# The state-space mixer's preparation moved from VectorE's program to GpSimd's

### Which function is being tuned?

```python
for l in range(DEPTH):
    u = x * (1.0 + scale[:, 0]) + shift[:, 0]
    y = _swiglu(u, ffn_w13[l, 0], ffn_w2[l, 0])      # first FFN, D_FF = 2816
    ...
    y = _hybrid_mixer(u, ...)                        # holds _s5_glu
    ...
def _s5_glu(u, lam_re, lam_im, log_step, b_re, b_im, c_re, c_im, d_skip, glu_w, glu_b):
    ...
    dt = jnp.exp(log_step.astype(f32))[:, None]
    mag = jnp.exp(lr * dt)
    a_re, a_im = mag * jnp.cos(li * dt), mag * jnp.sin(li * dt)
    den = lr * lr + li * li
    kap_re = ((a_re - 1.0) * lr + a_im * li) / den
    kap_im = (a_im * lr - (a_re - 1.0) * li) / den
    bb_re = kap_re[..., None] * br - kap_im[..., None] * bi
    bb_im = kap_re[..., None] * bi + kap_im[..., None] * br
    ...
    _, _, s_re, s_im = lax.associative_scan(_complex_affine_combine, (a_re_t, a_im_t, bu_re, bu_im), axis=1)
```

### Which lines change?

The 27 small operations and the 42 table operations of each layer are written into GpSimd's program ahead of `powers(l, 0)`, in one run, gated by the parameters and by ScalarE's results. Each of the three fused multiply-adds of the angle reduction becomes a multiply and an add. The reciprocal and the two products with it stay on VectorE and move to the head of `b_blocks`; the semaphore counts follow.

```diff
@@ -93,6 +93,7 @@
 HT = T // 2
 TABLE_STEPS = (1, 2, 4, 8, 16, 32, 64)
 ROT_STEPS = 6 * len(TABLE_STEPS)
+S5_STEPS = 23
 Z_ORDER = ("ud0", "cq", "ud1", "qi", "qb0", "kk", "t0", "qb1", "t1", "ka", "qa0", "qk0", "qk1", "qk2", "qk3", "qa1",
            "oc0", "oc1", "v0", "v1")
 ZN = {name: n for n, name in enumerate(Z_ORDER)}
...
-                pe.wait_ge(sem("b_blk_ready"), l * 4 + 4)
+                pe.wait_ge(sem("b_blk_ready"), l * 7 + 7)
...
-                step = [0]
-                STEPS = 24
-
-                def s5(ins):
-
-                    ins.then_inc(sem("s5_step"), 1)
-                    step[0] += 1
-                    v.wait_ge(sem("s5_step"), l * STEPS + step[0])
-
-                lr, li = prm[:, R_LR:R_LR + 8], prm[:, R_LI:R_LI + 8]
-
-                def s5_angles():
-
-                    v.wait_ge(sem("prm_ready"), l + 1)
-                    v.wait_ge(sem("dt_ready"), l + 1)
-                    v.tensor_tensor(S5["lrdt"], lr, S5["dt"], ALU.mult).then_inc(sem("lrdt_ready"), 1)
-                    s5(v.tensor_tensor(S5["th"], li, S5["dt"], ALU.mult))
-
-                    s5(v.tensor_scalar(S5["n"], S5["th"], INV_2PI, MAGIC, ALU.mult, ALU.add))
-                    s5(v.tensor_scalar(S5["n"], S5["n"], MAGIC, None, ALU.subtract))
-                    s5(v.scalar_tensor_tensor(S5["r"], S5["n"], -TWO_PI_1, S5["th"], ALU.mult, ALU.add))
-                    s5(v.scalar_tensor_tensor(S5["r"], S5["n"], -TWO_PI_2, S5["r"], ALU.mult, ALU.add))
-                    s5(v.scalar_tensor_tensor(S5["r"], S5["n"], -TWO_PI_3, S5["r"], ALU.mult, ALU.add))
-                    v.tensor_scalar(S5["r0"], S5["r"], PI_BELOW, -PI_BELOW, ALU.min, ALU.max).then_inc(sem("angle_ready"), 1)
-
...
                 def b_blocks():
 
                     v.wait_ge(sem("params_loaded"), (l + 1) * 16 * PARAM_DMAS)
+                    v.wait_ge(sem("s5_step"), (l + 1) * S5_STEPS)
+                    v.reciprocal(S5["rden"], S5["den"]).then_inc(sem("b_blk_ready"), 1)
+                    v.wait_ge(sem("b_blk_ready"), l * 7 + 1)
+                    v.tensor_tensor(S5["k_re"], S5["k1"], S5["rden"], ALU.mult)
+                    v.tensor_tensor(S5["k_im"], S5["k3"], S5["rden"], ALU.mult).then_inc(sem("b_blk_ready"), 1)
+                    v.wait_ge(sem("b_blk_ready"), l * 7 + 2)
                     kre = S5["k_re"].unsqueeze(2).to_broadcast([P, 8, 16])
                     kim = S5["k_im"].unsqueeze(2).to_broadcast([P, 8, 16])
                     bt = [t.rearrange("p (i c) -> p i c", c=16) for t in (sc[:, 0:P], sc[:, P:2 * P], sc[:, 2 * P:3 * P], tokv[:, 0, 0:P])]
                     v.tensor_tensor(bt[0], b_raw[:, 0, :, :], kre, ALU.mult)
                     v.tensor_tensor(bt[1], b_raw[:, 1, :, :], kim, ALU.mult)
                     v.tensor_tensor(bt[2], b_raw[:, 1, :, :], kre, ALU.mult)
-                    s5(v.tensor_tensor(bt[3], b_raw[:, 0, :, :], kim, ALU.mult))
+                    v.tensor_tensor(bt[3], b_raw[:, 0, :, :], kim, ALU.mult).then_inc(sem("b_blk_ready"), 1)
+                    v.wait_ge(sem("b_blk_ready"), l * 7 + 3)
                     for two_ in range(2):
                         ph = slice(64 * two_, 64 * two_ + 64)
                         v.tensor_tensor(b_blk[ph, 0, :, 16 * two_:16 * two_ + 16], bt[0][ph], bt[1][ph], ALU.subtract
...
-                def table_ops(k, ops):
...
-                steps = lambda *ks: tuple((k, range(6)) for k in ks)
-                TABLE_AT = ({3: steps(0, 1), 4: steps(2, 3), 5: steps(4), 6: steps(5), 7: ((6, range(0, 3)),), 8: ((6, range(3, 6)),)},
-                            {5: steps(0, 1, 2, 3, 4), 6: steps(5, 6)})[l]
-
                 for c in range(CHUNKS - 1):
                     ffn_chunk(l, 0, c)
                     if l and c < 4:
                         residual(l - 1, 2, c)
-                    if c == 3:
-                        s5_poles()
-                    for k, ops in TABLE_AT.get(c, ()):
-                        table_ops(k, ops)
-                    if c == 4:
-                        s5_inverse()
-                    if c == 5:
-                        s5_gains()
                     if c == 9:
                         c_blocks()
                         b_blocks()
@@ -1422,15 +1341,12 @@
                     if c == 1:
                         v.wait_ge(sem("prm_turned"), l + 1)
                         v.tensor_copy(prm[:, :], PS[:, 7, 0:ROWS]).then_inc(sem("prm_ready"), 1)
-                    if c == 2:
-                        s5_angles()
 
...
+                step = [0]
+
+                def s5(ins):
+
+                    ins.then_inc(sem("s5_step"), 1)
+                    step[0] += 1
+                    g.wait_ge(sem("s5_step"), l * S5_STEPS + step[0])
+
+                lr, li = prm[:, R_LR:R_LR + 8], prm[:, R_LI:R_LI + 8]
+
+                def s5_angles():
+
+                    g.wait_ge(sem("prm_ready"), l + 1)
+                    g.wait_ge(sem("dt_ready"), l + 1)
+                    g.tensor_tensor(S5["lrdt"], lr, S5["dt"], ALU.mult).then_inc(sem("lrdt_ready"), 1)
+                    s5(g.tensor_tensor(S5["th"], li, S5["dt"], ALU.mult))
+
+                    s5(g.tensor_scalar(S5["n"], S5["th"], INV_2PI, MAGIC, ALU.mult, ALU.add))
+                    s5(g.tensor_scalar(S5["n"], S5["n"], MAGIC, None, ALU.subtract))
+                    s5(g.tensor_scalar(S5["t1"], S5["n"], -TWO_PI_1, 0.0, ALU.mult, ALU.add))
+                    s5(g.tensor_tensor(S5["r"], S5["t1"], S5["th"], ALU.add))
+                    s5(g.tensor_scalar(S5["t1"], S5["n"], -TWO_PI_2, 0.0, ALU.mult, ALU.add))
+                    s5(g.tensor_tensor(S5["r"], S5["t1"], S5["r"], ALU.add))
+                    s5(g.tensor_scalar(S5["t1"], S5["n"], -TWO_PI_3, 0.0, ALU.mult, ALU.add))
+                    s5(g.tensor_tensor(S5["r"], S5["t1"], S5["r"], ALU.add))
+                    g.tensor_scalar(S5["r0"], S5["r"], PI_BELOW, -PI_BELOW, ALU.min, ALU.max).then_inc(sem("angle_ready"), 1)
+
+                def s5_poles():
+
+                    g.wait_ge(sem("sin_ready"), l + 1)
+                    s5(g.tensor_tensor(S5["sh2"], S5["sinh"], S5["sinh"], ALU.mult))
+                    s5(g.tensor_scalar(S5["cos"], S5["sh2"], -2.0, 1.0, ALU.mult, ALU.add))
+
+                    g.tensor_copy(cos_t[:, :, 1:2], S5["cos"].unsqueeze(2)).then_inc(sem("rot_start"), 1)
+                    g.tensor_copy(sin_t[:, :, 1:2], S5["sin"].unsqueeze(2)).then_inc(sem("rot_start"), 1)
+                    s5(g.tensor_tensor(S5["a_re"], S5["rho"], S5["cos"], ALU.mult))
+                    s5(g.tensor_tensor(S5["a_im"], S5["rho"], S5["sin"], ALU.mult))
+                    s5(g.tensor_scalar(S5["am1"], S5["a_re"], 1.0, None, ALU.subtract))
+
+                def s5_inverse():
+
+                    s5(g.tensor_tensor(S5["t1"], lr, lr, ALU.mult))
+                    s5(g.tensor_tensor(S5["t2"], li, li, ALU.mult))
+                    s5(g.tensor_tensor(S5["den"], S5["t1"], S5["t2"], ALU.add))
+                    s5(g.tensor_tensor(S5["k1"], S5["am1"], lr, ALU.mult))
+                    s5(g.tensor_tensor(S5["k2"], S5["a_im"], li, ALU.mult))
+
+                def s5_gains():
+
+                    s5(g.tensor_tensor(S5["k1"], S5["k1"], S5["k2"], ALU.add))
+                    s5(g.tensor_tensor(S5["k3"], S5["a_im"], lr, ALU.mult))
+                    s5(g.tensor_tensor(S5["k4"], S5["am1"], li, ALU.mult))
+                    s5(g.tensor_tensor(S5["k3"], S5["k3"], S5["k4"], ALU.subtract))
+
+                def table_ops(k, ops):
+
+                    m = TABLE_STEPS[k]
+                    lo, hi = slice(1, 1 + m), slice(m + 1, 2 * m + 1)
+                    t4 = [rot_flat[:, 512 * q:512 * q + 8 * m].rearrange("p (i n) -> p i n", i=8) for q in range(4)]
+                    cm = cos_t[:, :, m:m + 1].to_broadcast([P, 8, m])
+                    sm = sin_t[:, :, m:m + 1].to_broadcast([P, 8, m])
+                    at = l * ROT_STEPS + 6 * k
+                    g.wait_ge(sem("rot_start"), l * 2 + 4)
+                    for op in ops:
+                        if op < 4:
+                            if k:
+                                g.wait_ge(sem("rot_step"), at)
+                            src, by = ((cos_t, cm), (sin_t, sm), (sin_t, cm), (cos_t, sm))[op]
+                            g.tensor_tensor(t4[op], src[:, :, lo], by, ALU.mult).then_inc(sem("rot_step"), 1)
+                        elif op == 4:
+                            g.wait_ge(sem("rot_step"), at + 4)
+                            g.tensor_tensor(cos_t[:, :, hi], t4[0], t4[1], ALU.subtract).then_inc(sem("rot_step"), 1)
+                        else:
+                            g.wait_ge(sem("rot_step"), at + 4)
+                            g.tensor_tensor(sin_t[:, :, hi], t4[2], t4[3], ALU.add).then_inc(sem("rot_step"), 1)
+
+                s5_angles()
+                s5_poles()
+                s5_inverse()
+                s5_gains()
+                if l == 0:
```

(6 more changed lines are left out.)

### What did one profiled run look like?

How to read it: one execution, slowest core, us unless ns; L and a number is a source line. 1 busy time by engine, 2 the same in 40 slices (tenths; PEclk the granted TensorE clock), 3 DMA queues, 4 the chain that set the end, 5 groups by cost and what they waited for, 6 DMA issues and landing times.

```text
span 1068.2 us, 17086 instructions
## 1 busy us (share of the span) xinstructions
PE 1011.7 (95%) x6901; PEld 895.3 (84%) x6901; DVE 902.7 (85%) x1519; ACT 425.9 (40%) x583; POOL 35.9 (3%) x56
## 2 busy tenths in 40 slices
PE   1999989999999999999999999999999999999996
PEld 1889989897875699999989989998888559999995
DVE  6789999988979899999889999998797779865564
ACT  0536334422372444344444453341246344344442
POOL 1000000003000000000000000000300000000000
PEclk9999999989999999999999999999899999999999
DMA  9889898972264579999957896997134338655641
GB/s 370 303 307 321 302 308 306 340 185 80 77 231 144 210 273 326 334 321 322 338 200 249 310 313 213 305 334 202 45 125 147 130 110 285 237 180 175 236 158 40
DMA packets 184585, 250.84 MB, mean 235 GB/s; under 512 B 25452, under 2 KB 133296, under 8 KB 183484
## 3 DMA queue, kind: packets, MB, share of 16 engines
q1 hardware_dynamic: 184508, 249.76, 68.4%
HBM read 248.69 MB, written 1.05 MB: 234 GB/s over the span
## 4 chain that ended last, share of the span: by engine, by line
PE 63%; DVE 24%; ACT 4%; DMA 4%; issue 3%; SPq 1%; POOL 0%; POOLq 0%; DVEq 0%; ACTq 0%
PE PS L761 9%; PE PS L643 9%; PE PS L642 9%; PE PS L644 9%; DVE w_in_lo L1169 6%; PE PS L666 5%; PE PS L670 4%; PE PS L669 4%; DVE acc L1101 4%; PE PS L987 2%; PE PS L768 2%; DVE w_out_lo L1174 2%; DMA xn<-in_ada_w_dram 2%; ACT w_in_hi L1821 2%; DVE qk_tanh L1101 1%
## 5 line engine op out<-in xcount | busy, mean ns | idle before, releaser
L642 PE MATMUL PS<-u_hi,w_in_hi 128*128 128x256 f32 x1280 | 352.1, 275 | 0.0
L643 PE MATMUL PS<-u_lo,w_in_hi 128*128 128x256 f32 x1280 | 352.0, 275 | 0.0
L644 PE MATMUL PS<-u_hi,w_in_lo 128*128 128x256 f32 x1280 | 352.0, 275 | 0.0
L642 PEld LDWEIGHTS PS<-u_hi,w_in_hi 128*128 128x128 f32 x1280 | 245.6, 192 | 1.2
L643 PEld LDWEIGHTS PS<-u_lo,w_in_hi 128*128 128x128 f32 x1280 | 245.6, 192 | 1.0
L644 PEld LDWEIGHTS PS<-u_hi,w_in_lo 128*128 128x128 f32 x1280 | 245.8, 192 | 0.0
L1169 DVE TENSOR_TENSOR w_in_lo<-w_in_ring,w_in_hi 128x2048 fp32r<-128x2048 f32 x88 | 201.2, 2288 | 22.4 <-ACT w_in_hi L1821 22.4
L1821 ACT ACTIVATE w_in_hi<-w_in_ring 128x2048 fp32r<-128x2048 f32 x88 | 167.5, 1908 | 5.7 <-DMA w_in_ring<-in_ffn_w_dram 5.5
L1814 ACT ACTIVATE arena<-PS 128x256 f32<-128x256 f32 x88 | 33.9, 385 | 264.5 <-PE PS L644 245.4
L666 PE MATMUL PS<-w_out_hi,h_parts 128*128 128x512 f32 x320 | 127.6, 399 | 12.0 <-DVE h_parts L1163 11.8
L1832 ACT ACTIVATE w_out_hi<-w_out_ring 128x1024 fp32r<-128x1024 f32 x80 | 80.6, 1055 | 125.6 <-PE PS L670 125.6
(11 more groups left out here) (323 smaller groups left out, 1268.7 us busy)
## 6 DMA issues: line engine op xcount, KB each, us to landing
w_in_ring<-in_ffn_w_dram SPq DMA_DIRECT2D x88, 1024.0 KB, 7.8
arena<-in_ada_w_dram SPq DMA_DIRECT2D x30, 2048.0 KB, 8.1
w_out_ring<-in_ffn_w_dram SPq DMA_DIRECT2D x44, 1024.0 KB, 6.7
w_in_ring<-in_w_in_dram SPq DMA_DIRECT2D x6, 1024.0 KB, 7.3
w_in_ring<-in_w_in_dram SPq DMA_DIRECT2D x10, 512.0 KB, 5.1
w_out_ring<-in_w_out_dram SPq DMA_DIRECT2D x4, 1024.0 KB, 8.4
w_in_ring<-in_w_in_dram SPq DMA_DIRECT2D x2, 2048.0 KB, 8.7
w_in_ring<-in_w_out_dram SPq DMA_DIRECT2D x4, 1024.0 KB, 6.1
```

The lines of the kernel that those rows point to most:

```text
L642: pe.matmul(y, hi, u_moving(u_hi, kt), start=(i == 0), stop=False)
L643: pe.matmul(y, hi, u_moving(u_lo, kt), start=False, stop=False)
L644: mm = pe.matmul(y, lo[:, kt, half, :], u_moving(u_hi, kt), start=False, stop=(i == KT - 1))
```

### How fast was the old version?

| | before |
|---|---|
| time, median of 3 runs (lowest, highest) | 1070.08 us (1068.72, 1070.69) |
| the profiled execution: its time; its span | 1070.92 us; 1068.2 us |
| PE busy | 1011.7 us (95%) |
| DVE busy | 902.7 us (85%) |
| ACT busy | 425.9 us (40%) |
| POOL busy | 35.9 us (3%) |
| mean granted TensorE clock, share of full speed | 0.989 |
| chain that ended last, share of span | PE 63%, DVE 24%, ACT 4%, DMA 4%, issue 3% |
| preparation on DVE, layer 0, sum of its 7 stretches in the timeline | 15.9 us |
| preparation on DVE, layer 1, sum of its 5 stretches | 16.1 us |
| PE waits for `h_parts` of DVE, 80 to 226 us (layer 0) | 5.5 us in 9 waits |
| the same, 565 to 742 us (layer 1) | 2.5 us in 4 waits |

### Did it help?

The kernel needs nearly the same time, 0.39% less.

| | before | after |
|---|---|---|
| time, median (lowest, highest) | 1070.46 us (1066.34, 1073.90), 20 runs | 1066.55 us (1063.75, 1071.96), 20 runs |
| ratio to before, 95% interval | | 0.9961 (0.9948 to 0.9973) |
| the profiled execution: its time; its span | 1070.92 us; 1068.2 us | 1071.96 us; 1070.1 us |
| VectorE busy; GpSimd busy | 902.7; 35.9 us | 889.9; 143.9 us |
| layer 0, chunks 2 to 9 (start of chunk 2 to start of chunk 10) | 138.9 us | 139.8 us |

The change makes the kernel 0.4% faster; I had forecast 0.5% slower. The execution that was profiled after the change was the slowest of its 20, with a mean granted clock of 0.976, so its span can't be held against that of before; its stages can, where the clock is read beside them.

What follows compares the result with a forecast made beforehand. It took VectorE to bound layer 0's first FFN and TensorE most of layer 1's. Layer 0's +3.6 us and layer 1's loss of about 4, less 1 per layer for ScalarE, gave +5.6: 1075.5 us, between 1062 and 1088.

Steps and rivals of the forecast that it cites:

- What bounds the kernel: First FFN: VectorE sets layer 0's pace, 18.31 us per chunk with preparation, 14.83 without; TensorE bounds layer 1 chunks at 15.90 us.
- the gain of a free removal: If the preparation simply left VectorE's first FFNs: about 6.5 us gained in layer 0, about 2 us in layer 1.
- That it does not leave freely: In the FFN, GpSimd additions block VectorE instructions reading two SBUF operands; each 1.39 us addition cost VectorE about 0.9 us.
- The size of the blocking: Per layer, 11 us from the table's columns plus 5 us from 69 instructions: 16 us taken back for 15.3 removed.
- two additions beside scans of 0.39 us: Mixer scans, source of the width price: six took 4.16 us beside two GpSimd additions, about 0.9 us lost per addition.
- The path of layer 1: Layer 1's first FFN: expected to lose about 4 us, reckoned as for layer 0.
- The path of layer 0: Chunks 2 to 9: four at 14.83 us, 16 us blocking, 65.3 us near TensorE's floor, 1.9 us tail: 142.5 us, +3.6.
- ScalarE's earlier sine: ScalarE's sine comes earlier, giving back 1 us per layer.

### Why was the prediction wrong?

The prediction was 1075.5 us, 5.4 us slower; measured were 1066.55 us, ratio 0.9961 (0.9948 to 0.9973), and, timed a second time, 1068.34 us, ratio 0.9982 (0.9965 to 0.9999).

**What bounds the kernel.** It said that VectorE sets the pace in layer 0 and TensorE's floor of 15.9 us a chunk in most of layer 1. That held: with the table narrowed to 8 columns, layer 0's chunks 4 and 5 take 15.8 and 15.9 us. It put the gain of a free removal at 6.5 us in layer 0; chunks 2 to 9 went from 138.9 to 133.5 to 133.7 us in each of the three kernels that removed the crowding. For layer 1 it put 2 us. From chunk 1 to chunk 10 of its first FFN, 149.7 us before, the changed kernel took 148.2 and 148.0 us and the kernel with layer 1 alone moved 148.0 us: 1.5 to 1.8 us less. The whole FFN came out 2.3 and 1.8 us shorter in two traces and 0.5 us longer in the third, as the clock at its ends differed.

**That it does not leave freely.** It said that GpSimd instructions reading SBUF block VectorE's two-operand instructions. That held too: beside 512-wide table operations the pair of output splits grew from 2.35 to 3.75 us, while the product with an operand in PSUM stayed at 0.41 us.

**The size of the blocking: the step that failed.** It reckoned 16 us per layer, 11 us from the width and 5 us from a fixed 0.07 us for each of 69 instructions. Measured were 7.4 us in layer 0 and 6.0 us in layer 1, less than half. The fixed part is all but absent: with all 42 table operations 8 columns wide, VectorE's instructions are 0.3 and 0.2 us longer in sum than before the change. The part from the width came from two additions beside scans of 0.39 us; beside VectorE's instructions of 0.3 to 2.3 us the rest of the 7.4 and 6.0 us makes half to two thirds of that price per column. GpSimd does a part of the waiting there (8-wide operations of 0.21 us took up to 2.3 us).

**The path of layer 1: a second step that failed.** It expected layer 1 to lose about 4 us "by the same reckoning" as layer 0. But the widest operations fall there into chunks 5 and 6, which have no modulation block (eight multiply-adds of VectorE); in chunk 6 VectorE waits 1.4 and 1.2 us for ScalarE beside them, and the blocking goes into such slack. With the narrow table, which blocks hardly at all, chunks 1 to 10 take 147.8 us, only 0.2 to 0.4 us less. Layer 1 keeps its gain.

**The path of layer 0.** It expected 142.5 us for chunks 2 to 9, with the blocking spread over four chunks that VectorE bounds. That was near what the two traces show, 139.8 and 141.1 us, but by luck: with 7.4 us in place of 16 its sum gives 133.9 us. Most of the difference is crowding, a term that it did not have: most of the blocking falls between 126 and 143 us, and chunk 5 took 19.8 us instead of 17.4. TensorE waits 3.8 us there, and its granted clock falls to 0.63 to 0.69 for some 4 us (full before). From its first product with the hidden tiles of chunk 4 to that of chunk 6 TensorE takes 37.7 us in both traces, against 31.8 us with the narrow table. It then runs at its floor, where nothing can be caught up. With the same operations held apart over chunks 4 to 8, the instructions of VectorE were still 6.6 us longer in sum, yet that stretch took 32.9 us, chunks 2 to 9 133.5 us and the kernel 1064.07 us (ratio 0.9920, 0.9900 to 0.9940). So the crowding costs 4.8 us. The other 1.5 to 2.9 us between 133.5 us and the two traces lie in chunk 2, before any wide operation, behind a fall of the clock near 72 us that the trace of the kernel with the operations held apart doesn't have; the cause of that stays open.

**So the measured outcome** is about what layer 1 gains, with layer 0 at nought, as the crowding takes back most of what the move frees there. With layer 1's preparation moved alone the kernel took 1067.11 us (ratio 0.9955, 0.9937 to 0.9972), the same as with both. In the profiles that is 1.5 to 1.8 us of the first FFN of layer 1. About 0.9 us more lies outside the profiled span: the device time exceeds the span by 2.7 us in the runs of the kernel before and by 1.8 us in those of the changed one. That difference was measured, and its cause was not looked for. What is left of the 2.2 to 3.9 us, and of the 5.1 us with layer 1 alone, was not traced to a stage: stages can differ by 3 us between two traces of one kernel, with the clock (layer 1's mixer took 128.8 us at a mean clock of 0.97 and 125.8 us at 0.99 in those of the changed one). Of the 1 us per layer that the prediction took off for ScalarE's earlier sine no run shows the worth; ScalarE's waits for the angles, 1.2 and 3.2 us before, are gone.

**What was in it.** With the 27 small operations a layer moved and the table left on VectorE, the kernel took 1064.55 us (ratio 0.9941, 0.9922 to 0.9961). The small ones are the cheap part to move; the table's two widest steps cost the rest: put back on VectorE alone they gave 1062.50 us (ratio 0.9933, 0.9909 to 0.9957).

### What carries over to other kernels?

Before work goes to GpSimd beside a busy VectorE, sort it by width: 69 operations of 8 columns cost VectorE 0.3 us, while those of 512 columns took part of their time back from the VectorE instructions beside them that read two SBUF operands. Then ask where they fall and not only how much they cost: about the same blocking cost 4.8 us more when it came in one stretch and starved TensorE than spread over chunks with about 1 us of slack each. The price for contention read from short instructions (0.39 us) did not hold for long ones here.

### What did the runs show of the hardware?

- The contention goes both ways and is uneven. An 8-wide GpSimd operation takes 0.21 us alone and 2.27 us beside a 2.3 us subtraction of VectorE, while VectorE loses 0.3 us in sum to 69 operations of that width. The Trainium skill, "SBUF — State Buffer", section "Who interferes with whom", has the pair of ports as an exclusive lock, with the loser blocked fully. By GpSimd's side the trace agrees; by VectorE's side 69 instructions of at least 0.2 us would then cost up to 14 us a layer (an estimate from that page's rule and the 0.2 us of the trace), and with the narrow table 0.3 us was seen, so the measurement decides: the 0.2 us of a narrow operation are not time in which VectorE is kept out.
- The cost goes with the width: with table steps up to 128 columns on GpSimd, VectorE's instructions are 0.8 us longer in sum in a layer, with the 256 and 512 columns too 7.4 and 6.0 us.
- A short starvation of TensorE costs twice: in both traces of the changed kernel the granted clock, full at 132 us, fell to a mean of 0.69 or 0.63 in 4 us of the trace, in or right behind a stretch of 4 us in which TensorE was busy for 2.3 and 1.5 us. From the hidden tiles of chunk 4 to those of chunk 6 TensorE took 5.9 us more than with the narrow table: 3.8 us of waiting, and 2.1 us by which the same products took longer (busy 33.9 us instead of 31.8). With the narrow table TensorE is busy throughout there and the clock stays full.
- In three profiles (two of the changed kernel, one with the narrow table) the clock also fell between 28 and 44 us and between 68 and 80 us, before any moved instruction runs; in the other five it did not, among them the one with the widest operations held apart, whose GpSimd program has the same operations. Why is open. VectorE starts chunk 2 no later for it (79.5 to 80.9 us, 80.9 before), but TensorE reaches the hidden tiles of chunk 2 at 86.1, 87.0 and 89.0 us there and at 85.1 to 86.3 us in the other five.
